# A hybrid attention and RWKV-7 layer: column norms by transpose, values centred by VectorE, and TensorE's small products between fewer weight pieces

**Trace summary.** How to read it: one execution, slowest core, us unless ns; L and a number is a source line. 1 busy time by engine, 2 the same in 40 slices (tenths; PEclk the granted TensorE clock), 3 DMA queues, 4 the chain that set the end, 5 groups by cost and what they waited for, 6 DMA issues and landing times.

```text
span 191.3 us, 4860 instructions
## 1 busy us (share of the span) xinstructions
PE 179.6 (94%) x1982; PEld 156.2 (82%) x1982; DVE 117.9 (62%) x284; ACT 96.8 (51%) x184; POOL 91.6 (48%) x54
## 2 busy tenths in 40 slices
PE   7979999999999999999899899999999989999980
PEld 6779999999999987888777678886997967778870
DVE  0898568938727998660225759448146795456672
ACT  4793799754246630436322365652551946261342
POOL 4088538999959440089649007140314228144000
PEclk9999999999999999999999999999999999999998
DMA  6997843657497428795743401603033030800022
GB/s 224 320 347 242 316 141 114 200 189 218 82 232 287 142 64 186 187 287 179 248 146 113 159 5 19 204 9 105 2 115 98 15 110 3 329 0 5 0 110 110
DMA packets 14648, 28.03 MB, mean 147 GB/s; under 512 B 7546, under 2 KB 7930, under 8 KB 14626
## 3 DMA queue, kind: packets, MB, share of 16 engines
q1 hardware_dynamic: 14482, 27.52, 45.9%
q10 hardware_dynamic: 144, 0.20, 0.3%
HBM read 25.88 MB, written 1.84 MB: 145 GB/s over the span
## 4 chain that ended last, share of the span: by engine, by line
PE 81%; DVE 7%; DMA 5%; issue 2%; ACT 2%; POOL 1%; DVEq 0%; ACTq 0%
PE bank L1144 19%; PE bank L1146 18%; PE bank L1145 18%; DMA w_raw<-in_k 3%; PE bank L1348 2%; PE bank L1391 2%; DMA xt<-in_x 2%; DVE tmp_a L998 2%; PE bank L1401 1%; PE bank L1235 1%; PE bank L1208 1%; PE bank L1307 1%; PE bank L1495 1%; PE bank L1367 1%; PE bank L1502 1%
## 5 line engine op out<-in xcount | busy, mean ns | idle before, releaser
L529 POOL TENSOR_TENSOR w_lo<-w_raw,w_hi 128x1024 fp32r<-128x1024 f32 x35 | 85.2, 2446 | 74.9 <-ACT w_hi L561 74.7
L561 ACT ACTIVATE w_hi<-w_raw 128x1024 fp32r<-128x1024 f32 x39 | 41.0, 1057 | 29.7 <-DMA w_raw<-in_ak 12.0
L1144 PE MATMUL bank<-u_hi,w_hi 128*128 128x256 f32 x144 | 41.6, 289 | 0.0
L1145 PE MATMUL bank<-u_hi,w_lo 128*128 128x256 f32 x144 | 40.7, 283 | 0.0
L1146 PE MATMUL bank<-u_lo,w_hi 128*128 128x256 f32 x144 | 40.7, 283 | 0.0
L1144 PEld LDWEIGHTS bank<-u_hi,w_hi 128*128 128x128 f32 x144 | 27.6, 191 | 0.3
L1145 PEld LDWEIGHTS bank<-u_hi,w_lo 128*128 128x128 f32 x144 | 27.6, 192 | 0.0
L1146 PEld LDWEIGHTS bank<-u_lo,w_hi 128*128 128x128 f32 x144 | 27.6, 191 | 0.0
L1144 PE MATMUL bank<-w_hi,u_hi 128*128 128x512 f32 x48 | 19.7, 410 | 0.0
L1145 PE MATMUL bank<-w_hi,u_lo 128*128 128x512 f32 x48 | 18.8, 391 | 0.0
L1146 PE MATMUL bank<-w_lo,u_hi 128*128 128x512 f32 x48 | 18.8, 391 | 0.0
(11 more groups left out here) (211 smaller groups left out, 319.6 us busy)
## 6 DMA issues: line engine op xcount, KB each, us to landing
w_raw<-in_wo SPq DMA_DIRECT2D x8, 512.0 KB, 3.5
w_raw<-in_k SPq DMA_DIRECT2D x4, 512.0 KB, 6.5
w_raw<-in_r SPq DMA_DIRECT2D x4, 512.0 KB, 5.2
w_raw<-in_v SPq DMA_DIRECT2D x4, 512.0 KB, 4.3
w_raw<-in_ga SPq DMA_DIRECT2D x4, 512.0 KB, 4.9
w_raw<-in_aq SPq DMA_DIRECT2D x4, 512.0 KB, 6.8
w_raw<-in_ak SPq DMA_DIRECT2D x4, 512.0 KB, 5.9
w_raw<-in_av SPq DMA_DIRECT2D x4, 512.0 KB, 5.2
```

The source lines that it names most:

```text
L529: nc.gpsimd.tensor_tensor(w_lo[n % SLOTS][:, :, :], w_raw[n % RAW_SLOTS][:, :, :], w_hi[n % SLOTS][:, :, :].bitcast(f32), ALU.subtract).th ...
L561: A(w_hi[n % SLOTS][:, :, :], w_raw[n % RAW_SLOTS][:, :, :], ACT.Copy).then_inc(hi_done, 1)
L1144: mm(out, a_hi, b_hi, start=first, stop=False, skip_group_check=True)
L1145: mm(out, a_lo, b_hi, start=False, stop=False, skip_group_check=True)
```

**Old kernel.**

| | before |
|---|---|
| median of 3 runs | 193.11 us (192.54 to 194.01) |
| the profiled execution | 193.22 us, span 191.3 us |
| TensorE matmul busy | 179.6 us (94%), 1982 instructions |
| VectorE busy | 117.9 us (62%) |
| ScalarE busy | 96.8 us (51%) |
| GpSimd busy | 91.6 us (48%) |
| DMA | 28.03 MB, mean 147 GB/s |
| granted TensorE clock | 0.996 of full speed |

**Task.**

```python
u = rms_norm(x, norm_gain)                       # x: 256 tokens x 1024
p = u @ w_in                                     # attention q k v gate, RWKV r k v w a, gate
q, k, v = rotary(p_q), rotary(p_k), p_v          # 8 heads of 64
y_a = causal_softmax(q k^T / 8) v * silu(p_gate) # one block of 256 keys, so plain causal attention
# RWKV-7, per head, after the token shift:
kk = k * k_k
kk = kk * rsqrt(max(sum(kk * kk), 1e-24))        # norm over a head's 64 channels
for t in tokens:
    sa = state @ -kk[t]
    state = state * w[t] + outer(sa, kk[t] * a[t]) + outer(v[t], k[t])
    y[t] = state @ r[t]
y = (y - mean(y)) * rsqrt(var(y) + eps) * gn_gain + gn_bias     # mean and var over a head's 64 channels
y_b = (y + sum(r * k * r_k) * v) * silu(p_gate_b)
h = x + concat(y_a, y_b) @ w_out
out = rms_norm(h, final_gain)
```

**Modification.**

- **Start.** In the piece `wd` the low parts follow each pair of high ones, and the early products of `k` come behind the third and fourth pair. The low part of piece 2 goes from GpSimd to VectorE.
- **Column norms** (`kn`, `nT`). The squares are no longer the stationary operand with two columns streamed. A 32-column indicator is stationary, 256 tokens are streamed, ScalarE copies the sums out, and two transposes bring them to tokens.
- **Centred v.** VectorE sums each head of `vT` and takes the mean off as it copies `v` out (ScalarE only copied). The output is linear in `v`, so it comes out centred, and the `mid` products are gone. ScalarE squares `Yc` directly and VectorE multiplies by the gate in `yg`.
- **Order.** The small products from `v` on stand in fewer places between weight pieces: after `av` 1, `av` 3, `gb` 1 and `wo` 2, and after `r` 3, TensorE has none.

```diff
...
 _at = 0
-for _name, _n in (("ident", P), ("head_mean", PAIRS * HEADS), ("center", P), ("head_sum", P), ("gram_mask", P), ("head_ind", 2),
+for _name, _n in (("ident", P), ("head_mean", PAIRS * HEADS), ("head_sum", P), ("gram_mask", P), ("head_ind", 32),
                   ("row_mask", 1), ("scan", 2 * SEQ), ("causal", 3 * P), ("cos", TT * HEAD),
...
     ("on", "dve", "lo", 0), ("xT", 0), ("xT", 1), ("xT", 2), ("xT", 3),
-    ("w", "wd", 0), ("on", "dve", "lo", 1), ("take", "wd"),
+    ("w", "wd", 0), ("on", "dve", "lo", 1), ("on", "dve", "lo", 2), ("take", "wd"),
     ("w", "k", 0), ("upw", 0), ("upw", 1), ("upa", 0), ("upa", 1), ("on", "dve", "lo", 4),
...
     ("w", "r", 0), ("clear", "y"),
-    ("w", "r", 1), ("kn", 0),
-    ("w", "r", 2), ("kn", 1), ("A", 0),
-    ("w", "r", 3), ("A", 1), ("take", "r"), ("rk",), ("rkp",),
+    ("w", "r", 1), ("kn",),
+    ("w", "r", 2), ("nT",), ("A", 0), ("A", 1),
+    ("w", "r", 3), ("take", "r"), ("rk",), ("rkp",),
     ("w", "v", 0),
...
     ("w", "aq", 2), ("on", "dve", "lo", 22), ("scatter", 2),
-    ("w", "aq", 3), ("take", "aq"), ("scatter", 3),
+    ("w", "aq", 3), ("rot", "aq", 0), ("rot", "aq", 1), ("scatter", 3),
     ("w", "ak", 0),
...
     ("w", "ak", 2), ("T1", 0), ("U1", 0), ("qT", 0), ("qT", 1),
-    ("w", "ak", 3), ("T1", 1), ("U1", 1), ("Y2", 0),
-    ("w", "av", 0), ("U2", 0), ("R", 0), ("take", "ak"),
-    ("w", "av", 1), ("spread_in",), ("SA", 0), ("vT", 1), ("bT", 1), ("Y2", 1), ("kT", 0), ("kT", 1), ("S", 0), ("gram", 1),
-    ("w", "av", 2), ("norm", 0), ("norm", 1), ("St", 0), ("Yc", 0), ("U2", 1),
-    ("w", "av", 3), ("take", "av"), ("PT", 0), ("PT", 1), ("S", 1), ("norm", 2), ("norm", 3), ("R", 1),
-    ("w", "gb", 0), ("vT", 2), ("bT", 2), ("SA", 1), ("gram", 2), ("PV", 0), ("PT", 2), ("PT", 3), ("St", 1), ("S", 2), ("Yc", 1),
-    ("w", "gb", 1), ("R", 2), ("norm", 4), ("norm", 5), ("PV", 1), ("vT", 3), ("bT", 3),
-    ("w", "gb", 2), ("SA", 2), ("PT", 4), ("PT", 5), ("gram", 3), ("St", 2), ("S", 3), ("PV", 2), ("Yc", 2), ("norm", 6), ("norm", 7),
-    ("w", "gb", 3), ("R", 3), ("take", "gb"), ("PT", 6), ("PT", 7), ("SA", 3), ("mid", 0),
-    ("w", "wo", 0), ("on", "act", "hi", 38), ("PV", 3), ("Yc", 3), ("var", 0), ("rstd", 0),
-    ("w", "wo", 1), ("spread", 0), ("on", "dve", "gn", 0, 0), ("on", "dve", "gn", 0, 1), ("mid", 1), ("on", "act", "hi", 39),
-    ("w", "wo", 2), ("on", "act", "gn", 0, 0), ("on", "act", "gn", 0, 1), ("var", 1), ("on", "act", "hi", 40), ("rstd", 1),
+    ("w", "ak", 3), ("T1", 1), ("U1", 1), ("rot", "ak", 0), ("Y2", 0),
+    ("w", "av", 0), ("U2", 0), ("R", 0), ("rot", "ak", 1),
+    ("w", "av", 1),
+    ("w", "av", 2), ("SA", 0), ("Y2", 1), ("bT", 1), ("vT", 1), ("kT", 1), ("kT", 0), ("St", 0), ("S", 0), ("norm", 0), ("norm", 1), ("gram", 1), ("spread_in",), ("take", "av"), ("Yc", 0), ("U2", 1),
+    ("w", "av", 3),
+    ("w", "gb", 0), ("PT", 0), ("PT", 1), ("S", 1), ("norm", 2), ("R", 1), ("vT", 2), ("norm", 3),
+    ("w", "gb", 1),
+    ("w", "gb", 2), ("SA", 1), ("PV", 0), ("Yc", 1), ("gram", 2), ("St", 1), ("PT", 3), ("PT", 2), ("vT", 3), ("S", 2), ("PV", 1), ("R", 2), ("bT", 2), ("norm", 4), ("bT", 3), ("norm", 5),
+    ("w", "gb", 3), ("SA", 2), ("PT", 5), ("PT", 4), ("S", 3), ("gram", 3), ("PV", 2), ("St", 2), ("Yc", 2), ("norm", 6), ("norm", 7), ("R", 3), ("take", "gb"), ("PT", 6), ("PT", 7), ("var", 0), ("SA", 3),
+    ("w", "wo", 0), ("rstd", 0), ("on", "act", "hi", 38), ("PV", 3), ("Yc", 3), ("yg",), ("spread", 0),
+    ("w", "wo", 1), ("on", "dve", "gn", 0, 0), ("on", "dve", "gn", 0, 1), ("on", "act", "hi", 39), ("var", 1),
+    ("w", "wo", 2), ("on", "act", "gn", 0, 0), ("on", "act", "gn", 0, 1), ("rstd", 1), ("on", "act", "hi", 40),
     ("w", "wo", 3), ("spread", 1), ("gn", 1, 0), ("gn", 1, 1),
...
                 put(("out", 1, 2), "aux", keep=True)
-        elif item[0] not in ("take", "decay", "kk", "rk", "inv", "norm", "gn", "a_out", "gather", "t_out", "scatter", "sq", "clear", "masks", "w1", "gains", "bk1", "rkp", "rstd", "spread_in", "last"):
-            if item[0] == "kn":
-                if item[1] == 0:
-                    put(("kn",), "aux")
-            elif item[0] == "spread":
+        elif item[0] not in ("take", "decay", "kk", "rk", "inv", "norm", "gn", "a_out", "gather", "t_out", "scatter", "sq", "clear", "masks", "w1", "gains", "bk1", "rkp", "rstd", "spread_in", "last", "yg", "rot"):
+            if item[0] == "spread":
                 for j in range(2):
...
         gn_hl = sb("gn_hl", [40, 2, P], f32r)
-        yz = sb("yz", [P, PAIRS, P])
+        v_sum = sb("v_sum", [P, CHUNKS, HEADS])
         g_b = sb("g_b", [P, PAIRS, SEQ])
...
         g_a = r1
+        sums = thw[:, 0, :]
...
...
                         A(rn[:, p, :], k_bank[:, p % 2 * SEQ:(p % 2 + 1) * SEQ], ACT.Square, scale=pm("k_k", p)).then_inc(kk_sq, 1)
+                elif kind == "kn":
+                    act.wait_ge(thw1_done, 2)
+                    act.wait_ge(cs_done, 2)
+                    copy_out(item, sums, lambda b: b[:, 0:SEQ])
                 elif kind == "neg":
...
                         copy_out(("av", t), v_att[:, t, :], lambda b: b[:, :])
-                elif kind == "vT":
-                    if a[0] >= 2:
-                        taken(act, "Yc", a[0] - 2)
-                        taken(act, "St", a[0] - 2)
-                    copy_out(item, sav[C:P, a[0] % 2, :, :], lambda b: b[C:P, :].rearrange("p (h v) -> p h v", h=HEADS))
                 elif kind == "bT":
...
                 elif kind == "Yc":
-                    copy_out(item, yc[:, :, a[0] * C:(a[0] + 1) * C], pairs_v)
-                elif kind == "mid":
-                    bank = full_bank(act, item)
-                    A(gn_r[:, a[0], :, :], tiles_v(bank), ACT.Square).then_inc(csq_done, 1)
+                    c = a[0]
+                    y = pairs_v(full_bank(act, item))
+                    A(gn_r[:, c // 2, :, c % 2 * C:(c % 2 + 1) * C], y, ACT.Square).then_inc(csq_done, 1)
+                    if c < CHUNKS - 1:
+                        empty(A(yc[:, :, c * C:(c + 1) * C], y, ACT.Copy), item)
                 elif kind == "var":
...
                                               units(kp)[:, 8 * j:8 * j + 8, :], ALU.mult), ("k", j))
-                elif item == ("kn", 1):
-
-                    bank = full_bank(dve, ("kn",))
+                elif kind == "nT":
+
+                    bank = full_bank(dve, item)
                     for cc in range(2):
                         for par in range(2):
-                            src = bank[64 * cc:64 * cc + 64, 0:2 * TT * PAIRS].rearrange("p (t a s) -> p t a s", a=PAIRS, s=2)
+                            src = bank[64 * cc:64 * cc + 64, 0:TT * P].rearrange("p (t a s) -> p t a s", a=PAIRS, s=32)
                             dst = nrm[64 * par:64 * par + 64, :].rearrange("p (t b a) -> p t b a", t=TT, b=2)
                             ins = V.tensor_scalar(dst[:, :, cc, :], src[:, :, :, par], 1e-24, -1.0, ALU.max, ALU.mult)
-                    empty(ins, ("kn",))
-                    taken(dve, "kn")
+                    empty(ins, item)
+                    taken(dve, "nT")
                     V.reciprocal(d_neg[:, :], nrm[:, :]).then_inc(d_done, 1)
...
                         empty(shift(pad_a, "v", j, [v1[:, 2 * j + i, C:C + SEQ] for i in range(2)]), ("v", j))
-                elif item in (("take", "aq"), ("take", "ak")):
+                elif kind == "rot":
                     dve.wait_ge(rk_prod, 1)
-                    for t in range(TT):
-                        rotate(a[0], t, rot if a[0] == "aq" else rot_k, t + (0 if a[0] == "aq" else TT))
+                    name, t = a
+                    rotate(name, t, rot if name == "aq" else rot_k, t + (0 if name == "aq" else TT))
                 elif kind == "bonus":
...
                             V.tensor_scalar(g_b[:, p, :], g_b[:, p, :], drv[:, HALF_GAIN, p:p + 1], None, ALU.mult).then_inc(gb_done, 1)
+                elif kind == "vT":
+                    c = a[0]
+                    v = full_bank(dve, item)[C:P, :].rearrange("p (h v) -> p h v", h=HEADS)
+                    V.tensor_reduce(v_sum[C:P, c, :], v, AX.X, ALU.add).then_inc(v_summed, 1)
+                    dve.wait_ge(v_summed, c + 1)
+                    if c >= 2:
+                        taken(dve, "Yc", c - 2)
+                        taken(dve, "St", c - 2)
+                    sums = v_sum[C:P, c, :].unsqueeze(2).to_broadcast([C, HEADS, HEAD])
+                    empty(V.scalar_tensor_tensor(sav[C:P, c % 2, :, :], sums, -1.0 / HEAD, v, ALU.mult, ALU.add), item)
                 elif kind == "SA":
...
                         V.tensor_tensor(new, new, p_end, ALU.mult).then_inc(st_done, 1)
-                elif kind == "mid":
-                    t = a[0]
-                    bank = full_bank(dve, item)
+                elif kind == "yg":
+
+                    last = CHUNKS - 1
+                    for c in range(last):
```

(81 more changed lines are left out.)

**After the run.** New time over old: 0.9917, so faster.

| | before | after |
|---|---|---|
| median | 193.26 us (20 runs) | 191.63 us (20 runs, 190.45 to 194.01) |
| ratio to before | | 0.9917, 95% interval 0.9891 to 0.9944 |
| the profiled execution | 193.22 us, span 191.3 us | 192.32 us, span 190.5 us |
| TensorE busy | 179.6 us | 177.6 us |
| VectorE busy | 117.9 us | 124.4 us |

A forecast was written before the change was run, and what follows sets the result against it. TensorE was taken to bound the kernel, 179.6 us busy of a 191.3 us span. The terms -1.0 - 2.1 - 1.2 - 0.9 + 0.3 + 1.7 summed to -3.2 us, so 189.9 us, between 187.5 and 192.7 us.

The forecast's parts named there:

- plus 1.7 us for new waits: In the long runs: four banks in turn, two more VectorE operations per `vT`, `S` 3 and `PT` 6 together; plus 1.7 us.
- Start, forecast minus 1.0 us: At the start: low `wd` products fill TensorE's 1.08 us wait for GpSimd, VectorE makes piece 2's low part; about minus 1.0 us.
- Centring product, minus 2.1 us: Ahead of `wo` pieces: the centring product of 1.13 us, made twice, leaves TensorE; minus 2.1 us.
- Gathering, minus 1.2 us: After `r` 3, `av` 1, `av` 3, `gb` 1, `wo` 2: five runs of small products fewer, 0.25 us each; minus 1.2 us.
- the wait for chunk 0's copies, minus 0.9 us: Between `R` 0 and `SA` 0: a whole weight piece now lies there, so the wait for `sav` goes; minus 0.9 us.
- Norms, plus 0.3 us: At the column norms: four streams of 256 columns and two transposes cost about the same as 1.9 us or 0.3 us more.
- The slower case: In the two long runs: VectorE sets the pace, dependent pairs stall TensorE 1 to 2 us each; about 195.5 us, slower chance 0.13.

**Why the gain was half of the forecast.**

**Main cause.** The changed kernel runs one pair of VectorE operations, the softmax division of head 3, into two GpSimd weight splits that follow each other without a gap. The division takes 3.97 us instead of 0.55 us, the copies of the recurrence's solution for chunk 1 wait behind it, and TensorE stands idle for 2.29 us. In the profiled execution it then runs at half clock for a while, 1.2 us more. With that one division moved behind the copies and nothing else changed the kernel took 188.24 us, ratio 0.973 to the kernel before, instead of 191.63 us and 0.9917. The 3.4 us between the two agree with 2.3 + 1.2 us, and in the profiles the stretch that holds the collision, from the first `av` product to the first of `wo`, went from 54.99 to 51.69 us.

**The wait comes from VectorE and GpSimd together, not from the length of the run.** The division of head 3 began at 129.25 us and ended at 133.22 us; the splits ran from 128.36 to 133.07 us. Two other ways to keep the division off the splits gave nearly the same: done by ScalarE in the unchanged order 0.9791, and with the centring left out and v copied by ScalarE, so that VectorE reached the division before the splits, 0.973. The Trainium skill, "SBUF — State Buffer", section "SBUF: two separate sides", describes an exclusive lock on a port pair that VectorE in its two-port mode and GpSimd share, where the one that comes second waits for the other's whole instruction. The trace agrees: the first of the two operations ended at 130.85 us, behind the first split (about 130.7), and the second at 133.22 us, behind the second (133.07).

**Step that failed: plus 1.7 us for new waits.** The forecast set 1.7 us for four banks in turn, VectorE's extra operations, and the scores of head pair 3 (`S` 3) standing in one run with the transposes of their probabilities (`PT` 6). At `PT` 6 nothing of note came; after `gb` 3 there was one wait of 0.7 us, for the state. The large one lay elsewhere and was of another kind: 2.3 us at one place, with 1.2 us of lost clock behind it that the forecast had no term for. The collision alone was thus 3.5 us, twice the term. The warning stood in the profile of before, in VectorE's, GpSimd's and TensorE's rows:

```profile
151.90 2.65 DVE L998 TENSOR_SCALAR tmp_a<-tmp_a,amax 128x128 f32<-128x128 f32 x2
...
151.97 2.43 POOL L529 TENSOR_TENSOR w_lo<-w_raw,w_hi 128x1024 fp32r<-128x1024 f32 x1 [6.45 <-ACT w_hi L561]
...
154.69 0.52 PE L1367 MATMUL bank<-cst,tmp_a 128*128 128x128 f32 x3 [0.66 <-DVE tmp_a L998]
```

The 0.7 us wait for `tmp_a` came from one pair of divisions that took 2.65 us against 0.55 us beside a split. The forecast read it as a wait between dependent operations and not as VectorE held up by GpSimd. Another pair, at 115.39 us, took 2.75 us beside a split, and no wait of TensorE is put down to it.

**Start, forecast minus 1.0 us: not confirmed.** TensorE reached the first product of the first `k` piece at 15.1 to 15.8 us in six profiles with the new start, against 16.08 us before and 15.80 us with the old start put back. That last kernel took 191.98 us, ratio 0.9911 against 0.9917, so nothing of the start is seen at the end. The profiles show where a lead is lost: at the column norms TensorE waited 0.6 to 1.1 us for ScalarE's squares in all six, and the kernel before not at all. The norms began at 33.6 to 34.1 us, where before it was 33.64 us.

**Centring product, minus 2.1 us: right as a removal, too large in size.** The forecast took the product's 1.13 us record twice (which is 2.3 and not 2.1 us). In the profile of before the next piece begins 0.57 us behind the product's start (155.75 and 156.32 us), and the second product of that piece comes 0.63 us behind the first, where behind other small products it is 0.33 us; so one is worth about 0.9 us. The stretch from the first `wo` product to the last went from 29.3 us (156.32 to 185.64) to 27.3 us (157.57 to 184.87). One `var` of 1.0 us had moved ahead of it, which leaves 1.0 us for one centring product and one run of small products, against 1.3 us in the forecast. The replacement, eight VectorE operations of 0.69 us, shows no cost by itself: with them left out the kernel was at 0.973, as it was with them and without the collision. But two of them pushed the division into the splits.

**Gathering, minus 1.2 us, and the wait for chunk 0's copies, minus 0.9 us: right in direction.** The 0.9 us wait went as forecast. Three of the five runs of small products that fell away lie between the first `av` product and the first of `wo`, so 0.7 + 0.9 = 1.6 us of the forecast belong to that stretch. From single profiles, without the collision and without the `var` that moved into it, it took 50.7 us. The old order with the new products took 52.2 us, 1.5 us more, 1.0 us of which were waits for the centring; the kernel before took 53.1 us, or 52.5 us without its centring product, 1.8 us more. A clean whole-kernel number was not had, since the old order with the new products runs into a collision of its own (5.24 us for four gate scalings of 1.14 us, 3.8 us of wait, granted clock 0.50 for 5 us) and ended at 1.0074. In the profile of the changed kernel GpSimd's splits come in close pairs three times behind the first `av` product, in that of the kernel before twice.

**Norms, plus 0.3 us: too dear.** The forecast set 1.9 to 2.2 us for the four streams of 256 columns and the two transposes. They took 0.64 and 0.38 us, since the streams, with 32 output rows each, ran beside each other. But they start only when ScalarE has squared all four parts, where the kernel before began with the first half, and that is the wait of 0.6 us (up to 1.1 us in other profiles) told above.

So the sum of the gains was about right: 4.9 us forecast, and 5.2 us measured once the collision is away (193.49 to 188.24 us). The agreement of its parts is not shown. Ahead of the first `av` product lie the start, the norms and one run of small products, and the six profiles with the new start reached it anywhere between 100.98 and 103.33 us, against 103.22 us before, in part by idle times of TensorE of up to 1.4 us for which no releaser shows. The slower case was also added up loosely: 193.1 - 4.9 + 7 is 195.2 us and not 195.5.

**What to carry to other kernels.**

Before predicting a new order, look for VectorE operations that are several times longer than their twins and lay GpSimd's operations beside them: such an operation is a hold-up that moves with every microsecond gained elsewhere, and what matters is what stands behind it in VectorE's queue. Put what TensorE needs next ahead of operations that GpSimd can hold up, or give those to ScalarE (here 0.973 and 0.9791 instead of 0.9917). And an experiment that undoes an order compares two sets of collisions; read its trace before using its ratio.

**What the runs showed of the hardware.**

- Operations of VectorE differ in what a GpSimd split does to them, by these single rows. In the changed kernel a `TENSOR_SCALAR` on only 128x2 elements (L984, 0.17 us otherwise) took 1.75 us from 123.68 beside a split, while a `RECIPROCAL` of the same size at 129.05 took 0.17 us with a split running. With the division on ScalarE the two copies of the solution out of PSUM began at 130.51 us, inside a split (129.91 to 134.60), and took 0.75 us, as they do alone.
- The same idle time of 2.3 us was followed by a granted clock of 0.50 (1.2 GHz) in the changed kernel's profiled execution and of 1.00 (2.4 GHz) in that of the kernel with the old start; where it fell, `gram` took 2.08 us instead of 1.16 us. The Trainium skill, "TensorE: Matmul & The Clock Gate", Part 1, has a monitor of the array's activity that switches between these two levels, and the rows agree with the two levels.
- Four matmuls of 128 rows by 32 columns, each with 256 streamed, placed at different 32-row groups of the output, took 0.64 us together (8 records), where the four of 128x128 with 256 streamed in `bonus` took 1.89 us. The Trainium skill, "TensorE: Matmul & The Clock Gate", Part 3, says that small tiles of the array can run at the same time, and the trace agrees.
